# The order of work in the first group and the last half of a hybrid decoder layer, and the place of two transfers and two projections

### Which function is being tuned?

```
h = RMSNorm(x);  [q_a|k_a|v_a|q_r|f_r|i_r|g_r] = h @ W_in
A = sliding-window attention(q_a, k_a, v_a)   # window 128, 8 heads over 2 KV heads, sinks, partial rotary
R = gated linear recurrence(q_r, f_r, i_r)    # 4 heads of 128, chunks of 64, carried state
x = x + concat(RMSNorm(A), RMSNorm_head(R) * silu(g_r)) @ W_out
x = x + CrossAttn(RMSNorm(x), RMSNorm(mem))   # 4 heads, 256 memory tokens
x = x + SwiGLU(RMSNorm(x));  y = RMSNorm_final(x)
```

### What was edited?

- First group: `QKV0` orders k, qr, v, q0 to q3, with banks written out (`BANK0`, `SWAP0`); `swap("k", 0)` follows qr's projection and `swap("qr", 0)` follows v's. On ScalarE `sin_tables(0)` stands behind the copies of k and qr. GpSimd starts the weight loads when chunk 3 of x is there, not chunk 5.
- `hg("f", 2)` and `hg("f", 3)` move from half 1 into half 0, and `swa_sc(n1, 1)` of half 0 stands behind slot 7.
- Half 7: VectorE's `half_norm(7)` moves behind the half; ScalarE's `att_root(6)` and slot 3 change places.
- The joint: `att_scale(6)` ahead of `wout(2, 4)`'s addition, `att_sum(7)` and `hg_U(15)` ahead of `x_scores(0)`, `att_root(7)` ahead of `x_exp(0)`, `att_scale(7)` ahead of `hg_og(14)`.
- Transfers: weight units `xo` 2 and 3 are issued ahead of `hg_states(14)`; `XVT` is loaded ahead of the last half of the fourth group's x.

```diff
+QKV0 = ["k", "qr", "v", "q0", "q1", "q2", "q3"]
+BANK0 = {"k": 0, "qr": 1, "v": 2, "q0": 7, "q1": 4, "q2": 2, "q3": 3}
+SWAP0 = {"k": 5, "qr": 6}
...
@@ pe half
-        hg("f", a)
+        if hi != 1:
+            hg("f", a)
...
         slot(hi, 4)
+        if hi == 0:
+            hg("f", 2)
         swa_sc(n1, 0)
...
-        swa_sc(n1, 1)
+        if hi > 0:
+            swa_sc(n1, 1)
...
         slot(hi, 7)
+        if hi == 0:
+            swa_sc(n1, 1)
+            hg("f", 3)
...
@@ pe joint
+    att_sum(7)
+    hg_U(15)
     x_scores(0)
-    hg_U(15)
     hg_O(14)
     xb(0)
     hg_O(15)
     xb(1)
-    att_sum(7)
@@ act half
-        slot(hi, 3)
-        hg_exp(a)
-        swa_exp(n0, 1)
+        if hi < 7:
+            slot(hi, 3)
+            hg_exp(a)
+            swa_exp(n0, 1)
+        else:
+            hg_exp(a)
+            swa_exp(n0, 1)
+            slot(hi, 3)
...
+        if hi == 7:
+            att_root(hi - 1)
         slot(hi, 5)
         swa_den(n0)
@@ act first group
-    sin_tables(0)
-    for x in QKV:
+    for x in QKV0:
         if x == "v":
+            sin_tables(0)
             va_copy(0)
@@ dve half, four places
-        if hi != 1:
+        if hi not in (1, 7):
@@ dve joint
+    half_norm(7, ALL)
+    for hh in range(4):
+        att_scale(6, hh)
     wout(2, 4)
...
-    for k in range(4):
-        hg_rec(15, 2 * k, 2 * k + 2)
-        att_scale(6, k)
+    hg_rec(15, 0, 8)
+    for hh in range(4):
+        att_scale(7, hh)
     hg_og(14)
@@ pool
-    pool.wait_ge(*T["in_x05"].at(0))
+    pool.wait_ge(*T["in_x03"].at(0))
...
-    for u in (6, 7):
+    for u in (6, 7, 2, 3):
         load(("xo", u))
     hg_states(14)
@@ sp
+    sp.wait_ge(*P.att[0].take("xv", 2))
+    sp.dma_start(out=M.XVT[:, :, :]...)
     sp.wait_ge(*T["pe_att"].at(("av", 15)))
     x_load("3", 3, 3, 1)
-    sp.wait_ge(*P.att[0].take("xv", 2))
-    sp.dma_start(out=M.XVT[:, :, :]...)
```

More of the change, by code:

```diff
@@ L282, in _ring @@
 def _ring():
-    lst = [(x, 0) for x in QKV[0:6]]
+    lst = [(x, 0) for x in QKV0[0:6]]
     for hi in range(NHALF):
@@ L368, in dense @@
     def dense(self, key):
+        if key[0] in QKV and key[1] == 0:
+            self.bank[key] = BANK0[key[0]]
+            return self.bank[key]
+        if key[0] == "swap" and key[2] == 0:
+            self.bank[key] = SWAP0[key[1]]
+            return self.bank[key]
         self.bank[key] = self.turn
@@ L749, in half @@
         n0, n1 = 2 * hi, 2 * hi + 1
-        hg("f", a)
+        if hi != 1:
+            hg("f", a)
         if hi > 0:
             hg_T(c)
-        hg("f", b)
+        if hi != 1:
+            hg("f", b)
         half_sums(hi, [0])
@@ L840, in pe_program @@
     sums("n1", 0, 4)
-    for x in QKV:
+    for x in QKV0:
         qkv(x, 0)
+        if x == "qr":
+            swap("k", 0)
         if x == "v":
-            swap("k", 0)
-        if x == "q0":
             swap("qr", 0)
@@ L1216, in half @@
         swa_exp(n1, 0)
+        if hi == 7:
+            att_root(hi - 1)
         slot(hi, 5)
         swa_den(n0)
-        if hi > 0:
+        if 0 < hi < 7:
             att_root(hi - 1)
@@ L1255, in act_program @@
     hg_silu("g", 15)
+    att_root(7)
     x_exp(0)
@@ L1260, in act_program @@
     xb_copy(1)
-    att_root(7)
     xb_copy(2)
@@ L1646, in dve_program @@
     xb_copy(1)
-    for hh in range(4):
-        att_scale(7, hh)
     xb_copy(2)
@@ L1851, in pool_program @@
     pool.wait_ge(*P.qa.take("xw", 3))
-    for u in (6, 7):
+    for u in (6, 7, 2, 3):
         load(("xo", u))
     hg_states(14)
-    for u in range(2, 6):
+    for u in (4, 5):
         load(("xo", u))
@@ L1919, in sp_program @@
     sp.dma_start(out=M.W[:, 4:6, :], in_=M.kvs[:, 0:2048].rearrange("p (a b) -> p a b", a=2)).then_inc(*T["in_xk"].tick(0))
+    sp.wait_ge(*P.att[0].take("xv", 2))
+    sp.dma_start(out=M.XVT[:, :, :].rearrange("p a b -> p (a b)"), in_=M.kvs[:, 2048:4096]).then_inc(*T["in_xv"].tick(0))
     sp.wait_ge(*T["pe_att"].at(("av", 15)))
     x_load("3", 3, 3, 1)
-    sp.wait_ge(*P.att[0].take("xv", 2))
-    sp.dma_start(out=M.XVT[:, :, :].rearrange("p a b -> p (a b)"), in_=M.kvs[:, 2048:4096]).then_inc(*T["in_xv"].tick(0))
     for p, (g, t0, nt) in enumerate(FIN):
```

### What does the profiler show before the change?

One profiled execution on the slowest core, in us unless ns is written; L12 is line 12 of the kernel. 1 busy time (PEld: TensorE's weight loads), 2 busy tenths in 40 slices (PEclk: granted clock), 3 DMA queues, 4 the chain that ended last, 5 costly groups with the idle time before them and its releaser, 6 DMA issues.

```text
span 976.3 us, 17099 instructions; the slowest of 8 cores (973.7 to 976.3 us)
## 1 busy us (share of the span) xinstructions
PE 925.9 (95%) x5205; PEld 450.3 (46%) x5205; DVE 500.6 (51%) x909; ACT 423.0 (43%) x739; POOL 153.4 (16%) x311
## 2 busy tenths in 40 slices
PE   4888999999999789999999999999999999999996
PEld 1444475456456344444444444444444444444444
DVE  4268678597585766677683222332111342112377
ACT  3488877977878646555542111000111001111343
POOL 5113343223223241100020000100000000000000
PEclk9989999999999999999999999999999999999999
DMA  9994398653561774300237212221223221000036
GB/s 179 171 231 104 63 133 251 100 88 99 115 88 38 148 120 76 54 1 1 44 54 119 40 28 42 41 38 29 34 44 44 41 38 20 2 0 1 1 117 228
DMA packets 41557, 74.87 MB, mean 77 GB/s; under 512 B 3968, under 2 KB 9856, under 8 KB 41344
## 3 DMA queue, kind: packets, MB, share of 16 engines
q0 software_dynamic: 25488, 45.82, 31.3%
q1 hardware_dynamic: 15984, 27.96, 8.7%
HBM read 109.48 MB, written 9.44 MB: 122 GB/s over the span
## 4 chain that ended last, share of the span: by engine, by line
PE 86%; DVE 5%; issue 3%; ACT 2%; DMA 2%; SPq 0%; DVEq 0%; ACTq 0%; POOL 0%; POOLq 0%
PE PS L933 31%; PE PS L511 16%; PE PS L457 12%; PE PS L815 6%; PE PS L601 5%; PE PS L903 4%; PE PS L470 3%; PE PS L705 1%; PE PS L544 1%; DVE X L1773 1%; PE PS L723 1%; DMA T<-pos 1%; DVE H L1334 1%; PE PS L731 1%; PE PS L425 1%
## 5 line engine op out<-in xcount | busy, mean ns | idle before, releaser
L933 PE MATMUL PS<-HTF,W 128*128 128x512 bf16 x1408 | 304.9, 379 | 0.7 <-DVE HTF L1334 0.7
L933 PEld LDWEIGHTS PS<-HTF,W 128*128 128x128 bf16 x1408 | 137.7, 98 | 167.2 <-issue 1.4
L1299 ACT ACTIVATE GS<-PS 128x512 f32<-128x512 f32 x88 | 52.5, 597 | 345.2 <-PE PS L933 345.2
L1794 POOL DMA_DIRECT2D W<-wu x174 | 92.9, 550 | 556.8 <-PE PS L933 186.6
L1744 DVE TENSOR_TENSOR HID<-PS,GS 128x512 bf16<-128x512 f32 x88 | 60.9, 692 | 230.3 <-PE PS L933 229.2
L457 PE MATMUL PS<-H,W 128*128 128x512 bf16 x576 | 141.5, 389 | 10.1 <-DVE H L1334 5.9
L511 PE MATMUL PS<-HID,W 128*128 128x512 bf16 x480 | 103.9, 379 | 0.0
L1421 DVE TENSOR_TENSOR X<-PS,X 128x512 f32<-128x512 f32 x96 | 66.0, 691 | 72.2 <-PE PS L511 59.2
L457 PEld LDWEIGHTS PS<-H,W 128*128 128x128 bf16 x576 | 54.2, 99 | 76.2 <-issue 23.5
L511 PEld LDWEIGHTS PS<-HID,W 128*128 128x128 bf16 x480 | 47.0, 98 | 56.6
L1803 POOL TENSOR_SCALAR SGB<-ST,LG 128x128 bf16<-128x128 f32 x112 | 46.3, 414 | 102.3 <-DVE ST L1457 91.6
(11 more groups left out here) (144 smaller groups left out, 1044.9 us busy)
## 6 DMA issues: line engine op xcount, KB each, us to landing
W<-wu POOLq DMA_DIRECT2D x158, 256.0 KB, 5.2
X<-xT SPq DMA_DIRECT2D x12, 1024.0 KB, 10.9
yT<-X SPq DMA_DIRECT2D x6, 1024.0 KB, 4.3
W<-wu POOLq DMA_DIRECT2D x16, 224.0 KB, 3.3
X<-xT SPq DMA_DIRECT2D x8, 256.0 KB, 7.3
yT<-X SPq DMA_DIRECT2D x8, 256.0 KB, 2.2
T<-pos SPq DMA_DIRECT2D x4, 256.0 KB, 7.1
MEMX<-memT SPq DMA_DIRECT2D x1, 1024.0 KB, 31.4
```

The costliest lines, as they stand in the source:

```text
L933: mm = pe.matmul(M.PS[pb][:, :], lhsT=w[:, c * 128:(c + 1) * 128], rhs=M.HTF[g][:, c, :], start=c == 0, stop=c == 7)
L1299: act.activation(out=M.GS[pair % 2][:, :], in_=M.PS[pa][:, :], func=AF.Silu).then_inc(*T["act_gate"].tick())
L1794: pool.dma_start(out=dst, in_=M.wu[unit_of(key), :, 0:n]).then_inc(*T["w%d" % s].tick())
```

### How long did it take before?

| | |
|---|---|
| median of 3 runs (lowest to highest) | 978.28 us (977.96 to 978.54) |
| the profiled execution's own time | 977.35 us |
| its span on the slowest core (core 5) | 976.3 us |
| spans of the eight cores | 973.7 to 976.3 us |
| TensorE busy | 925.9 us, 95% |
| VectorE, ScalarE, GpSimd busy | 51%, 43%, 16% |

### What was predicted before the run?

TensorE, busy 925.9 of 976.3 us, bounds it; only idle and half-clock time can be won. Core 1: 975.4 - 3.6 - 4.3 - 0.9 = 966.6; 0.4 added, span 967.0, time 968.9 us; range 965.0 to 973.5.

### Faster or slower?

The kernel now needs 0.92% less time.

| | before | after |
|---|---|---|
| median (lowest to highest run) | 978.28 us (977.96 to 978.54) | 969.09 us (968.78 to 970.39) |
| the profiled execution's own time | 977.35 us | 969.03 us |
| its span, slowest core | 976.3 us (core 5) | 968.0 us (cores 1 and 3) |

The ratio is 0.9908, with a 95% interval of 0.9891 to 0.9925: 9.2 us faster by the medians, and 0.2 us from the 968.9 that was forecast.

A forecast was written before the change was run, and what follows sets the result against it.

The forecast's parts named there:

- 0.8 for the loads: First group: weight loads two chunks earlier share the DMA engines with x and the positions, costing 0.8 us.
- no wait for a weight shows in this group: First group: reason for putting no gain on the earlier weight loads.
- What decides is a transfer: Halves 0 and 1: x's second half for group 1 moves 3.6 us with its issue; any gain beyond is lost.
- TensorE then stands about 2 us for ScalarE: Half 1: if the lead grows to as much as 6.7 us, TensorE waits about 2 us for ScalarE.
- The hope for 3.1 us there: Half 0: filled waits might keep the clock up, saving at most 3.1 us of the half-clock stretch.
- The VectorE rival: Half 7 and joint: VectorE is the bound, 2.6 us more waits before `wout(2, 7)` or `xb(1)`; 971.5 us, chance 13%.
- gain 0.9: Joint: item 14's transposes to `x_scores(1)` take 27.4 us where core 1 had 28.3.
- The 2.0 us in `hg_O(15)` (or core 1's 1.5 for XVT) go: Joint: these TensorE waits vanish, since chain and transfer start earlier relative to their users.
- The start gains nothing lasting: Start: x's second half lands at 70.6 whatever its issue, the 3.6 us are lost; 972.5 us, chance 14%.
- The start gains more: Start: x's second half doesn't bind, so half 0's 3.1 us count as well; 965.8 us, chance 12%.
- Slower: Joint: x's last half of the fourth group lands too late for `wout(3, 0)`; about 981 us, chance 4%.
- No change: Whole kernel: the waits return elsewhere; 978 us, chance 3%.

The follow-up runs named there:

- both f back: The changed kernel with the two forget projections, items 2 and 3, put back in half 1, all else kept: 969.21 us, ratio 0.9911.
- the last experiment: The changed kernel with both forget projections and both joint transfers back, and weight loads behind chunk 5: 966.66 us, ratio 0.9881.
- late weight loads alone: The changed kernel with only the weight loads started after chunk 5 of x again: 968.69 us, ratio 0.9901.
- the start alone: The kernel before with only the first group's new order, banks and tables, weight loads still behind chunk 5: 973.82 us, ratio 0.9953.
- the f projections alone: The kernel before with only the two forget projections moved into half 0 and block 1's second scores behind slot 7: 979.33 us, ratio 1.0013.

### Why the prediction held, and where it did not

**The sum** came out: 968.9 us forecast, 969.09 measured; 3.6 + 4.3 + 0.9 forecast for the three stretches, 3.6 + 4.5 + 1.0 measured on the mean of the cores. Behind two of the three the reasons were wrong, and that the total is only 0.2 us off is partly luck. The span of the slowest core was forecast at 967.0 and measured at 968.0 (core 1: 966.6 and 968.0). The 1.98 us between span and median, carried over from before, was 1.1: two misses of about 1 us cancel.

**First group: right in cause.** The new order takes 4.0 us off the way from k to the first scores (28.4 us on the mean of the three profiles with the old order, 24.4 over the others). The forecast was 4.45 less 0.8 for the loads. H of the first group came 1.1 us later with the early loads, and k's projection 0.7, as means over 14 profiles, with the doubt on the chips said above. So the 0.8 was too small where it was put, at H, and close at TensorE, and "no wait for a weight shows in this group" was wrong: cores 3 and 4 of before began k's projection behind its weights. By the rule of the Trainium skill ("DMA: Bandwidth & Descriptors", section "Queues, rings and completion order") that each DMA engine serves its queues in turn, packet by packet, the estimate was 0.65 us, half of the shared time. The start moved by 1.2 us on the mean and the positions by 1.1, nearer the whole than the half; but single profiles lie up to 0.9 us from their mean, so these rows do not refute it.

**Half 0 and half 1: right in size, wrong in cause.** The step that failed is "What decides is a transfer ... everything gained beyond that in half 0 and 1 is given back to this wait". In the changed kernel the transfer was issued 4.7 us earlier than before on the mean and landed 5.2 us earlier, not 3.6, and on seven of eight cores something else came last. That was ScalarE's chain from the denominator to the tanh. The prediction saw it ("TensorE then stands about 2 us for ScalarE"), but it was 4.1 us on core 5, and not covered by the wait for the transfer. It is the forget move that laid it bare: that edit was booked at zero, and costs 1.0 us from k to H (both f back, early loads) or 1.5 (the last experiment against late weight loads alone). The cost is in the waits, 4.8 us in this part against 3.4 with both f back, and hardly in the half clock. The prediction's "the projections that covered this on TensorE are gone" was the sentence to price. With the cover back, the transfer does bind on about half the cores, at its new and earlier time. So the wait that the prediction named exists, once the forget move is taken back. That the stretch up to H of group 1 came to the 3.6 us of the forecast is luck.

**The half clock of half 0** did not go, it moved: 6.8 us of it on every core, now from about 58 us instead of 54 (before, core 1 had only 3.4), behind TensorE's new waits. The hope for 3.1 us there failed.

**Half 7: right in its sum.** 4.5 measured for 4.3, the wait before item 14's g projection 0.6 for the 1.0 expected. Both edits carry it, by undoing each.

**The joint: the net by luck.** The new waits were smaller than forecast: 0.5, 0.7 and 0.6 us for 0.9, 1.0 and 1.8. The VectorE rival is refuted by them. But the forecast was a gain of 0.9 from shorter waits on a core like core 1, which has no half clock there: 27.4 us where it took 28.3. Core 1 took 28.5. On the mean of the cores TensorE's idle time in the joint did not fall (3.5 and 3.6 us), and most of the 1.0 us is the half clock that four cores no longer have there. The prediction had that as an extra for core 5 alone. So the step "gain 0.9" failed in its cause. Beside that, the new order is worth 3.2 us against the old one, while the rest of the change costs the old order about 2.2, the difference between 31.3 us and 29.0. H in front of it is one reason, the moved transfers may be another, since XVT is waited for 2.2 us there; no run has the old order with the transfers back. With the new order the load of H is nearly free: with H back in half 7 the joint takes 27.9 us, against 28.1. The prediction had only the sum. "The 2.0 us in `hg_O(15)` (or core 1's 1.5 for XVT) go" was half right: the first went, and XVT is still waited for, 0.6 us on the mean.

**The transfers: not quite hidden.** The time does not show them, but by the marks their new places cost the joint about 0.6 to 0.8 us.

**Rivals.** "The start gains nothing lasting" fell with the landing times. "The start gains more" is true of the start alone (4.6 us by the time, 5.3 at H), and the forget move hides it. "Slower" did not occur; the f projections alone are slower by 0.13%. Its own arithmetic did not reach its time: an addition 8 us late would have made 977, still faster than before, and 9.4 us are needed to lose. "No change" did not occur.

### What carries over to other kernels?

Before moving work forward out of a stretch, ask what it covered there: two projections moved into idle time brought back as much idle time one half later. Price an edit by what is still there once the others are made: the joint's order is worth 3.2 us when the rest of the change is in place, while from before to after the joint gained 1.0. Look at the half clock beside the waits: a stretch can gain without a shorter wait, because some cores no longer fall to the low clock in it. And compare marks on all the cores and over several profiles before taking a shift of under 1 us for an effect: the first matmul alone moved by 1.1 us between profiles of kernels with the same start.

### What did the runs show of the hardware?

- Three idle stretches of TensorE close together (2.45, 0.82 and 0.86 us on core 5) were followed on all eight cores of the changed kernel by 6.8 us with a granted clock of 0.50, the 1.2 GHz level. With both f projections and both transfers back and the late loads, the stretch around 61 to 68 us ran at 1.00, but an equally long one at 0.50 lay earlier, at 48.0 us on core 3.
- In the joint, cores with 3.4 us at a granted clock of 0.50 took 29.5 to 30.0 us, and cores without it 28.3, in the same execution of the kernel before.
- Weight loads that started 1.2 us earlier on the mean went with a transfer on another queue, the positions, that landed 1.1 us later. This is a mean over eight and six profiles on different chips, with the DMA share at about 1 (0.99 and 1.01 from 11 to 17 us on core 3 of the changed kernel). XVT landed sooner behind item 14 (15.9 us against 16.7) when it was issued 0.5 us later, behind the last half of x, with two weight units loaded later as well; no run separates the two.
